# Encoder block with expert-choice experts: the final norm moved into the last expert

## The diff under test

The sums of the first 15 experts are loaded block by block (three buffers xf) while the last expert computes, normed there, and stored to y. The 196 rows of the last expert are read by index from the sums into rows_last. PE transposes the last expert's results, DVE adds them to rows_last, and after the norm two indexed transfers write these rows to y, once the stores of all blocks have landed. y now has the meta rows, too, which the host drops. Besides, PE waits for xe chunk by chunk at the start of an expert, ACT begins xe chunk by chunk and splits the first weight pieces ahead of a copy of the gates, and the results of an expert are scaled two blocks a step. Cut to its core (FIN_LOAD, FIN_LAG = 13, 2; FIN_SQ, FIN_NORM = 7, 9; XFR = 3; HS = 98):

```diff
 # SP
-            sp.wait_ge(added, N_EXP + 1)
-            sp.dma_start(g_fin[:, :], final_norm.partition_broadcast(P)).then_inc(g_in, 16)
-            for n in range(FULL):
-                sp.dma_start(xf[:, n, :], acc_d[n * P:(n + 1) * P, :]).then_inc(xf_in[n], 16)
-            for n in range(FULL):
-                sp.wait_ge(y3, n + 1)
-                sp.dma_start(y[n * P:(n + 1) * P, :], yo[:, n, :]).then_inc(y_out, 16)
-            sp.wait_ge(y_out, 16 * FULL)
+            def load_sum(k):
+                b = k % XFR
+                if k == 0:
+                    sp.wait_ge(added, N_EXP)
+                if k >= XFR:
+                    sp.wait_ge(y_out[b], 16 * (k // XFR))
+                sp.dma_start(xf[:, b, :], acc_d[k * P:(k + 1) * P, :]).then_inc(xf_in[b], 16)
+
+            def store_normed(k):
+                sp.wait_ge(y3, k + 1)
+                sp.dma_start(y[k * P:(k + 1) * P, :], xf[:, k % XFR, :]).then_inc(y_out[k % XFR], 16)
...
+            for n in range(FULL + FIN_LOAD + FIN_LAG):
+                if n < PIECES:
+                    load_piece(N_EXP - 1, slice(N_EXP - 1, N_EXP), n)
+                k = n - FIN_LOAD
+                if 0 <= k - FIN_LAG < FULL:
+                    store_normed(k - FIN_LAG)
+                if 0 <= k < FULL:
+                    load_sum(k)
 # ACT, step m of an expert
                     if m < NF - 1:
                         split_hi(e, m + LEAD)
-                    if e > 0 and m < BLOCKS:
-                        result_rows(e - 1, m)
+                    if e > 0:
+                        for t in range(2 * m, min(2 * m + 2, BLOCKS)):
+                            result_rows(e - 1, t)
+                    if last:
+                        sum_squares(m - FIN_SQ)
                     act.wait_ge(sum_done, i + 2 + CREDIT)
                     act.activation(sil[:, m % 2, :], gusum[:, m % 2, 0, :], ACT.Silu).then_inc(silu_done, 1)
 # ACT, behind y_part in step d
+                    if last:
+                        sum_squares(NF + d - FIN_SQ)
...
+            def sum_squares(k):
+                if 0 <= k < FULL:
+                    act.wait_ge(xf_in[k % XFR], 16 * (k // XFR) + 16)
+                    if k > 0:
+                        act.wait_ge(ss3, k)
+                    act.activation(ps[:, 6 * BANK:8 * BANK], xf[:, k % XFR, :], ACT.Square,
+                                   scale=D ** -0.5, accum_out=ms_f[:, k, :]).then_inc(ss3, 1)
 # DVE, step m of an expert, behind the split; in step d behind yT with NF + d
+                    if last:
+                        norm_rows(m - FIN_NORM)
                     dve.wait_ge(silu_done, i + 1)
...
+            def norm_rows(k):
+                if 0 <= k < FULL:
+                    dve.wait_ge(rstd3, k + 1)
...
+                    dve.scalar_tensor_tensor(out=xf[:, k % XFR, :], in0=xf[:, k % XFR, :], scalar=rstd_f[:, k, :],
+                                             in1=g_fin[:, :], op0=ALU.mult, op1=ALU.mult).then_inc(y3, 1)
+
+            def last_sums(half):
+                dve.wait_ge(yt_last, 4 * half + 4)
...
+                    dve.scalar_tensor_tensor(out=rows, in0=src, scalar=gate_last[:, hh:hh + 1],
+                                             in1=rows, op0=ALU.mult, op1=ALU.add).then_inc(sums_last, 1)
 # PE
-                pe.wait_ge(xe_lo_done, KD * (e + 1))
...
+                            if m == 0 and j == 0:
+                                pe.wait_ge(xe_lo_done, KD * e + k + 1)
...
+                    if last and d > 0:
+                        last_rows(e, d - 1)
+                if last:
+                    last_rows(e, KD - 1)
+
+            def last_rows(e, d):
...
+                for hh in range(2):
...
+                    ins = pe.transpose(out, yT[:, d % 2, hh * HS:(hh + 1) * HS], ident[:, :])
+                ins.then_inc(yt_last, 1)
 # POOL
-            scatter(N_EXP - 1)
+            for hh in range(2):
+                pool.indirect_dma_start(
+                    out=rows_last[:, hh, :], out_offset=None, in_=acc_d,
+                    in_offset=bass.IndirectOffsetOnAxis(ap=idx_last[:, hh:hh + 1], axis=0)).then_inc(rows_in, 16)
...
+            for b in range(XFR):
+                pool.wait_ge(y_out[b], 16 * (FULL // XFR))
+            for hh in range(2):
+                pool.wait_ge(y_last, hh + 1)
+                apart(pool)
+                pool.indirect_dma_start(
+                    out=y, out_offset=bass.IndirectOffsetOnAxis(ap=idx_last[:, hh:hh + 1], axis=0),
+                    in_=rows_last[:, hh, :], in_offset=None).then_inc(y_rows, 16)
+            pool.wait_ge(y_rows, 32)
```

More of the change, by code:

```diff
@@ L57 @@
 QUART = D // 4
+HS = SLOTS // 2
+XFR = 3
 KH, KW = 8, 16
@@ L83 @@
 TURNS = 4
+FIN_LOAD, FIN_LAG = 13, 2
+FIN_SQ, FIN_NORM = 7, 9
 PART = (N_PROMPT + N_META) // 2
@@ L196, in build @@
         idx_scatter = R("idx_scatter", [P, BLOCKS], u32)
+        idx_last = R("idx_last", [HS, 2], u32)
+        gate_last = R("gate_last", [HS, 2])
         ms_d = R("ms_d", [P, NT, UNITS])
@@ L294, in build @@
         w_lo = R("w_lo", [P, NW, PIECE], f32r)
+        xg_off = R.off
         xg = R("xg", [P, BLOCKS, QUART])
@@ L304, in build @@
         yT = R("yT", [P, 2, WIDE])
+        ye_off = R.off
         ye = R("ye", [P, BLOCKS, QUART])
-        R = Region(const_end)
+        xf = at("xf", [P, XFR, D], xg_off)
+        R = Region(ye_off)
+        rows_last = R("rows_last", [HS, 2, D])
         g_fin = R("g_fin", [P, D])
-        xf = R("xf", [P, FULL, D])
-        yo = R("yo", [P, FULL, D])
         ms_f = R("ms_f", [P, FULL, 1])
         rstd_f = R("rstd_f", [P, FULL, 1])
+        ss_last = R("ss_last", [HS, 2, 2])
+        ms_last = R("ms_last", [HS, 2])
+        rstd_last = R("rstd_last", [HS, 2])
         ps = ctx.enter_context(nc.psum_tensor("ps", [P, 8 * 512], f32))
@@ L374, in build @@
         g_in = sem("g_in")
-        xf_in = [sem(f"xf_in{n}") for n in range(FULL)]
-        ss3, ms3, rstd3, y3, y_out = sem("ss3"), sem("ms3"), sem("rstd3"), sem("y3"), sem("y_out")
+        xf_in = [sem(f"xf_in{b}") for b in range(XFR)]
+        y_out = [sem(f"y_out{b}") for b in range(XFR)]
+        ss3, ms3, rstd3, y3 = sem("ss3"), sem("ms3"), sem("rstd3"), sem("y3")
+        rows_in, yt_last, sums_last = sem("rows_in"), sem("yt_last"), sem("sums_last")
+        ss_last_a, ms_last_d, ms_last_p = sem("ss_last_a"), sem("ms_last_d"), sem("ms_last_p")
+        rstd_last_p, y_last, y_rows = sem("rstd_last_p"), sem("y_last"), sem("y_rows")
         block = ctx.enter_context(nc.Block())
@@ L497, in four_times, with half_rows @@
             return bass.AP(tensor=slots, offset=n * WIDE, ap=[[2 * WIDE, N_EXP], [BLOCK, BLOCKS], [0, 4], [1, BLOCK]])
+        def half_rows(hh, half):
+            return rows_last[:, hh, :].rearrange("p (q f) -> p q f", q=4)[:, :, half * P:(half + 1) * P]
         @block.sync
@@ L724, in _ @@
             sp.wait_ge(wo_lo_done, KD)
-            def load_expert(e, one, first):
-                for n in range(PIECES):
[L728 to L739, removed]
@@ L741, in _ @@
-            load_expert(0, slice(0, 1), True)
-            with sp.Fori(1, N_EXP) as e:
-                load_expert(e, bass.ds(e, 1), False)
-            sp.wait_ge(added, N_EXP + 1)
-            sp.dma_start(g_fin[:, :], final_norm.partition_broadcast(P)).then_inc(g_in, 16)
-            for n in range(FULL):
-                sp.dma_start(xf[:, n, :], acc_d[n * P:(n + 1) * P, :]).then_inc(xf_in[n], 16)
-            for n in range(FULL):
-                sp.wait_ge(y3, n + 1)
-                sp.dma_start(y[n * P:(n + 1) * P, :], yo[:, n, :]).then_inc(y_out, 16)
@@ L753, in _, with load_piece @@
-            sp.wait_ge(y_out, 16 * FULL)
+            def load_piece(e, one, n):
+                sp.wait_ge(lo_done, PIECES * e + n + 1)
+                if n < GU:
+                    c = n // 2
+                    src = (w_gate, w_up)[n % 2][one, :, c * FCH:(c + 1) * FCH].rearrange("o (k p) f -> p (o k) f", p=P)
+                    dst = raw[:, n % NRAW, :].rearrange("p (k f) -> p k f", f=FCH)
+                else:
+                    c = n - GU
+                    src = w_down[one, :, c * P:(c + 1) * P].rearrange("o (m p) n -> p (o m) n", p=P)
+                    dst = raw[:, n % NRAW, :].rearrange("p (m n) -> p m n", n=P)
+                sp.dma_start(dst, src).then_inc(raw_in[n % NRAW], 16)
@@ new lines, in load_sum @@
+            def load_sum(k):
[8 more added lines that the diff above has]
+                sp.dma_start(y[k * P:(k + 1) * P, :], xf[:, k % XFR, :]).then_inc(y_out[k % XFR], 16)
+            for n in range(PIECES):
+                if n == NRAW:
+                    sp.wait_ge(gather_in, 16 * BLOCKS)
+                load_piece(0, slice(0, 1), n)
@@ new lines, in _ @@
+            sp.dma_start(g_fin[:, :], final_norm.partition_broadcast(P)).then_inc(g_in, 16)
+            with sp.Fori(1, N_EXP - 1) as e:
+                for n in range(PIECES):
```

(102 more changed lines are left out.)

## The computation

```
affinity = softmax(hf @ w_router);  cap = 2 * n_tok // 16
gate, idx = top_k(affinity.T, cap)
xe = hf[idx]
a = xe @ w_gate;  b = xe @ w_up
ye = (silu(a) * b) @ w_down * gate[..., None]
out = zeros.at[idx].add(ye);  x = x + out
y = x * rsqrt(mean(x * x) + 1e-6) * final_norm
```

## Baseline

| what | value |
| --- | --- |
| time, median of 3 (lowest to highest) | 3085.76 us (3083.41 to 3088.85) |
| profiled execution | 3081.27 us |
| its span in the trace | 3079.5 us |
| PE busy, share of the span | 2903.9 us, 94% |
| DVE / ACT / POOL busy | 62% / 49% / 13% |
| one step m of the last expert: part copied at 2963.28, the next at 2967.94 us | 4.66 us |
| last copy behind a matmul starts | 3023.78 us |
| DMA share and rate, 2950 to 3000 us | 0.83, 233 GB/s |
| the same, 3000 to 3020 / 3040 to 3060 us | 0.00, 1 GB/s / 0.93, 349 GB/s |

### Its profile

How to read it: one execution, slowest core, us unless ns; L and a number is a source line. 1 busy time by engine, 2 the same in 40 slices (tenths; PEclk the granted TensorE clock), 3 DMA queues, 4 the chain that set the end, 5 groups by cost and what they waited for, 6 DMA issues and landing times.

```text
span 3079.5 us, 49154 instructions
## 1 busy us (share of the span) xinstructions
PE 2903.9 (94%) x19039; PEld 2727.4 (89%) x19039; DVE 1923.2 (62%) x3138; ACT 1513.9 (49%) x2587; POOL 412.1 (13%) x339
## 2 busy tenths in 40 slices
PE   7999999999987993999999999999999999999992
PEld 6888988777865882999999999999999999999992
DVE  6223334766666337677677767767767767777772
ACT  4233323433444222555665655666655656565562
POOL 1000000000001001011211220220221121131114
PEclk9999999999999996999999999999999999999996
DMA  5322221111011443788888888988988888888885
GB/s 157 101 72 73 66 68 33 42 29 29 25 62 44 142 132 102 229 236 258 231 241 237 252 240 240 258 236 232 260 237 234 261 231 240 248 237 241 241 229 183
DMA packets 651293, 532.03 MB, mean 173 GB/s; under 512 B 32599, under 2 KB 634743, under 8 KB 651075
## 3 DMA queue, kind: packets, MB, share of 16 engines
q1 hardware_dynamic: 629570, 499.62, 54.3%
q0 software_dynamic: 21504, 29.37, 4.6%
HBM read 474.35 MB, written 42.86 MB: 168 GB/s over the span
## 4 chain that ended last, share of the span: by engine, by line
PE 76%; DVE 3%; POOL 1%; issue 1%; DMA 1%; ACT 1%; SPq 0%; POOLq 0%; DVEq 0%; ACTq 0%
PE ps L1914 40%; PE ps L1915 18%; PE ps L1591 5%; PE ps L1832 4%; PE ps L1761 3%; PE ps L1723 3%; PE ps L1740 1%; DVE e_df L1278 1%; PE ps L1858 1%; PE ps L1759 1%; PE ps L1774 0%; POOL ms_f L2029 0%; PE ps L1820 0%; PE ps L1850 0%; ACT e_df L904 0%
## 5 line engine op out<-in xcount | busy, mean ns | idle before, releaser
L1914 PE MATMUL ps<-xe,w_hi 128*128 128x392 f32 x4096 | 1195.1, 364 | 21.1 <-DVE xe L1497 21.1
L1915 PE MATMUL ps<-xe,w_lo 128*128 128x196 f32 x4096 | 1034.5, 253 | 0.0
L1478 DVE TENSOR_TENSOR w_lo<-raw,w_hi 128x2048 fp32r<-128x2048 f32 x384 | 875.9, 2285 | 0.0
L1914 PEld LDWEIGHTS ps<-xe,w_hi 128*128 128x128 f32 x4096 | 770.3, 188 | 21.2 <-DVE xe L1497 21.2
L1915 PEld LDWEIGHTS ps<-xe,w_lo 128*128 128x128 f32 x4096 | 784.3, 191 | 0.0
L761 ACT ACTIVATE w_hi<-raw 128x2048 fp32r<-128x2048 f32 x384 | 731.9, 1911 | 23.4 <-DMA raw<-w_down_dram 23.2
L1914 PE MATMUL ps<-hid,w_hi 128*128 128x392 f32 x2048 | 596.8, 364 | 0.0
L1915 PE MATMUL ps<-hid,w_lo 128*128 128x196 f32 x2048 | 516.7, 252 | 0.0
L1915 PEld LDWEIGHTS ps<-hid,w_lo 128*128 128x128 f32 x2048 | 391.4, 191 | 0.0
L1514 DVE TENSOR_TENSOR gusum<-ps,part 128x392 f32<-128x392 f32 x256 | 145.1, 567 | 393.2 <-ACT part L761 393.2
L1914 PEld LDWEIGHTS ps<-hid,w_hi 128*128 128x128 f32 x2048 | 384.4, 188 | 0.0
(11 more groups left out here) (173 smaller groups left out, 3175.5 us busy)
## 6 DMA issues: line engine op xcount, KB each, us to landing
raw<-w_gate_dram SPq DMA_DIRECT2D x128, 1024.0 KB, 5.5
raw<-w_up_dram SPq DMA_DIRECT2D x128, 1024.0 KB, 5.5
raw<-w_down_dram SPq DMA_DIRECT2D x128, 1024.0 KB, 5.8
wqkv<-w_in_dram SPq DMA_DIRECT2D x24, 512.0 KB, 4.1
xt<-x_all_dram SPq DMA_DIRECT2D x12, 512.0 KB, 4.4
v_na<-v SPq DMA_DIRECT2D x64, 96.0 KB, 2.3
mixed_heads<-mix SPq DMA_DIRECT2D x96, 64.0 KB
mixs<-mixed_heads SPq DMA_DIRECT2D x12, 512.0 KB, 3.8
```

What stands on the lines that cost most here:

```text
L1478: dve.tensor_tensor(w_lo[:, n % NW, :], raw[:, n % NRAW, :], w_hi[:, n % NW, :].bitcast(f32), ALU.subtract).then_inc(lo_done, 1)
L1914: pe.matmul(out, w_hi[:, slot, cols], x.rearrange("p h n -> p (h n)"), start=first, stop=False)
L1915: return pe.matmul(out[:, 0:SLOTS], w_lo[:, slot, cols], x[:, 0, :], start=False, stop=last)
```

## Expected

TensorE bounds the last expert at 4.66 us a step; a new loop between engines was expected to decide. 70 + 3 - 38 - 3 = +32, about +21 with 4 us loads; taken +30: 3116 us, range 3092 to 3140.

## Timing with the edit

The kernel now needs 0.98% more time.

The changed kernel takes 3114.58 us (median of 4 runs, 3108.45 to 3116.85) against 3084.59 us for the kernel before (median of 4 runs beside it). The ratio is 1.0098, with a 95% interval of 1.0085 to 1.0111: slower by about 30 us. The profiled execution has a span of 3114.6 us.

The account below looks back on a forecast made before the run.

Parts of the forecast that it names:

- The circle's length: Last expert from m=9: norm, store, load and squares make 12 us a step instead of 4.66; six steps cost 44 us.
- the seventh: Last expert: the seventh slow step, which holds back the down projection, costs 9 us.
- the two steps with the first loads: Last expert: the first load of the sums costs 2.5 us.
- The down projection's steps: Last expert: waits for the down projection's three blocks cost about 14 us; transposes among the last matmuls about 3 us.
- the transposes: Last expert: transposes among the last matmuls cost about 3 us.
- The end: After the last matmul: the serial end of 55.7 us loses its twelve row blocks, leaving about 17.5 us; 38 us saved.
- The first expert: Start of the first expert: finer waits save about 3 us, since 2.88 us of xe no longer stand ahead of TensorE.
- The forecast of the other side: Last expert: loads stay ahead of ScalarE, steps keep 4.66 us, kernel ends at about 3049 us; faster given 0.13.

## Review

### Why the prediction was right

The main cause of the measured outcome is a circle of waits that the change builds into the steps of the last expert: VectorE norms block k-2, SyncE's queue stores it and only then loads block k, and ScalarE takes the squares of block k ahead of the silu of that very step. A step took 11.4 us in place of 4.65, with TensorE, VectorE, ScalarE and the DMA engines all partly idle. With the squares alone put one step later, nothing else changed, the kernel fell from 3114.6 to 3064.1 us, 20 us below the kernel before. With the load put ahead of the store in the queue instead, a step took 7.6 us and the kernel 3081.3 us.

- **The circle's length** was forecast from the old durations as 12 us a step: 3.6 to the end of the split, 1.3 for the norm, 0.5 for the issues, 5 for the load, 1.5 for squares and silu, and the rest between them. The trace has 11.2 to 12.1 us a step, with a load of 4.9 us in a step of 11.4. Beyond the old 4.65 us a step, six steps cost 40.9 us (forecast 44), the seventh up to the first down projection 7.9 (9), the two steps with the first loads 3.7 (2.5).
- **The down projection's steps** were forecast at 14 us for the waits for the three blocks loaded in them, and 3 for the transposes; measured together 15.3 us. The transposes were sized too high: undisturbed steps with them take 4.85 us in place of 4.65, so seven add 1.4 us. The 9, the 2.5, the 14 and the 3 were put down without a working; that the first three came out within 1.2 us each is in part luck.
- **The end** was forecast to shrink by 38 us to 17.5; it shrank by 35.2 to 20.5. The forecast gave no split of the 17.5. By the old durations 6.1 us followed the issue of the last store; from the end of the last indexed store's issue (3103.5 us) to the end of the span are now 11.1 us, and these 5 us are more than the whole miss.
- **The first expert** was forecast to start 3 us sooner behind its gathered rows; the time from the start of the transposes of these rows to the first matmul fell from 5.67 to 2.68 us. It is not seen in the total: that start came 3.1 us later, since the last pass of the router's selection ended about 5.6 us later, in instructions that the diff leaves alone. Runs of the kernel before range from 3077.5 to 3091.6 us, so such shifts are of the size of its own spread.
- **The forecast of the other side**, that the loads stay ahead of ScalarE and the kernel ends at about 3049 us, did not come about. The nearest run is one with nine of the twelve loads and stores left out, at 3054.7 us; with all of them the fastest took 3064.1 us.

The errors nearly cancel: 67.9 us lost in the last expert (forecast 73 with the transposes), 35.2 won at the end (38). The sum was +32 less a little for shorter loads, and the medians differ by 30. The circle, which carries most of the loss, was right in its mechanism and its size; that the total came within 2 us is partly luck, as runs of the kernel before alone spread over 14 us.

Two rivals were put aside by measurement. The transfers did not bind: in the slow steps the DMA share was 0.67 at 194 GB/s, and with the squares a step later, and the same bytes, it rose to 1.07 at 319 GB/s (the profile can count a share above 1) while the kernel got 50 us faster. The added work did not bind: with all squares and norms kept and only three blocks moved, steps took 4.49 us, with VectorE busy throughout. TensorE's granted clock did not decide either. It was 1.00 up to the waits and 0.81 in the mean of the slow stretch, between its two levels 0.50 (1.2 GHz) and 1.00 (2.4 GHz), and the matmuls of a weight piece's high part took 443 ns there in the mean, against 366 over the whole kernel. But from 2952 to 3079 us the chain of waits holds no piece of TensorE, so these slower matmuls held nothing up.

The Trainium skill's page "DMA: Bandwidth & Descriptors", section "Anatomy of one DMA — SWDGE (gpsimd) path", says that DMA engines do not wait on semaphores: a wait is spent on the issuing sequencer, ahead of the dispatch. The section is on POOL's transfers, and those here are SyncE's. The trace agrees: the store was issued 0.02 us after the norm's end, and the load 0.40 us behind the store, though its own buffer was free.

The Trainium skill's page "Perfetto Trace Analysis", section "Optimization Strategy", says that the same gap repeated on the engine that should be saturated can mean too few buffers, and also to look for what updates the awaited semaphore. Here the second advice leads to the cause: with the same three buffers, one step more between load and use took away 50 us.

### What to carry to other kernels

When work is laid into the steps of a busy loop, write down for each engine and queue what comes before what, and follow the waits around: if the circle refill, use, write back, refill closes within one step and is longer than the step's work, the step takes the length of the circle, whatever the bytes and busy times say. The cure that worked here is distance in the order, one step between the load's issue and its first use, without more buffers or bandwidth (neither of which was tried). A second way, not tried here, is to put work that nobody waits for behind, not ahead of, the instruction that the critical engine waits for: here the squares stood ahead of the silu.

### What the runs showed of the hardware that was not expected

Behind a last indexed store issued by POOL the span went on for 11.1 us after the issue (11.0 to 11.1 us in all four kernels that end with such a store), though the transfers were done by about 3106 us: the windows show 0.74 of DMA share up to 3106, 0.05 up to 3108 and nothing for the last 6.6 us. In the kernel before, whose last stores were issued by SyncE, 3.5 us of nothing followed. What fills these microseconds was not tried.
